# Low tiles filled by VectorE, one lane packed by ScalarE, new orders and weights in long runs, in a two-scan backbone layer on 8 cores

## The chip, the cores and the metric

The kernel runs on the 8 cores of one Trainium2 chip. Each core has TensorE (PE, matrix products; its weight loads are listed as PEld), VectorE (DVE), ScalarE (ACT), GpSimd (POOL) and SyncE (SP), which issues the transfers between HBM and the core's SBUF. The engines run their own instruction lists in order and wait for each other by semaphores. The metric is the time in microseconds of one execution on its slowest core, as a median of runs.

## What is computed

One layer over 2048 latent tokens and a prefix of 256 context tokens, width 1024. A conditioning vector gives shift, scale and gate rows by a product with `w_mod`. The normed and modulated tokens are projected by `w_in` into two head groups: four heads of a gated delta rule and four of gated linear attention. Each group is scanned in both directions over context and latent. After the scans come gated head norms, an output projection and a SwiGLU block. The part that matters here is the delta rule's chunk:

```python
silu_c = jax.nn.silu(c)
mod_x = (silu_c @ w_mod[layer] + b_mod[layer])[:, None, :]
...
decay = jnp.exp(jnp.where(incl, gc[..., :, None] - gc[..., None, :], -jnp.inf))
kb = k * beta[..., None]
lower = jnp.where(strict, jnp.einsum('bhnid,bhnjd->bhnij', kb, k) * decay, 0.0)
system = lower + jnp.eye(c, dtype=q.dtype)
sol = lax.linalg.triangular_solve(system, rhs, left_side=True, lower=True)
...
    v_new = u_n - jnp.einsum('bhck,bhkv->bhcv', w_n, s)
    s = s * gl_n[..., None, None] + jnp.einsum('bhck,bhcv->bhkv', kd_n, v_new)
```

## The kernel before

Each core owns 256 latent tokens, works in chunks of 128, and passes through three parts one after the other.

**Projection** (`stage_project`). SyncE issues `w_mod` in four pieces of 512 columns (L340, L347), the column vectors (L342), context and tables (L343, L344), then the first piece of the input weights (`load_w`, L337) and the small head vectors (L349, L350). A piece is a slice of columns out of a wider array, so one piece of `w_mod` (512 columns of 8 row blocks for each of the 128 partitions) lies in 8 runs of 2 KB for each partition, and the pieces of the input weights lie likewise. TensorE multiplies the four pieces by the conditioning vectors (L425, four passes of 16 products), ScalarE copies the resulting rows out (L606), exponentiates `a_log` (L603) and splits the first weights in two parts (L598); then the projection's products run (L467, L474).

**Mixers** (`stage_mixers`). Eleven steps, 0 to 10: two of context, seven of other cores' blocks, two of its own; in each, two lanes `d` = 0, 1, one for each direction. Before a step its system matrix has to be inverted. VectorE forms the system (L2058), its 32 x 32 blocks on the diagonal are packed (`pack`: by GpSimd at L1151 for the steps of groups 0 and 1, by ScalarE at L1700 for groups 2 and 3), transposed (`turn_blocks`, L2109), solved by 31 pairs of vector operations (L1171, L1174: group 0 by VectorE in portions called `few`, the other groups by GpSimd) and transposed back (`turn_solved`, L2120 and L2121). `GROUPS` holds the steps that are solved together: 0 to 2, 3 to 5, 6 to 8, 9 and 10. Then `spread` lays the solved blocks into the tiles of the inverse: four copies to the diagonal of `invT`, two to `low32` and two to `low64`, all by ScalarE (L1700; all tiles of these names appear as `low` and `invT` in the trace). TensorE and ScalarE then build the rest of the inverse in turns: `level_t4`, `level_xy4`, `level_t5`, `level_y5` (L1301 to L1331) are products, each followed by copies on ScalarE (`copy_t4` and so on, L1700).

The chain of states runs through the steps: `state_k` (TensorE, L1242), `residual` (VectorE, L2134), `solve` (TensorE), `new_v` (L2142), `update_a` (TensorE), `new_state_a` (L2151); a step ends with `turn_a` (L2163, L2166). The second state, `states_b`, is at L2085 to L2096.

**FFN** (`stage_ffn`). Output projection (L2569) and SwiGLU (L2601, L2615), from 887 us.

In the mixers the order of work on each engine is a list written out by hand: one call after the other in the blocks of TensorE, ScalarE, VectorE and GpSimd.

Of the kernel before, what the change touches and what calls it, by code (L numbers as in the profile page):

```python
# [15 lines left out]

# [16 lines left out]
D = 1024  # L33
# [3 lines left out]
HA = 4  # L37
# [195 lines left out]
def stage_project(nc, t, rec, ext, col, silu_c, sel, mod_sums, unit, first, early):  # L233
    with ExitStack() as ctx:
# [98 lines left out]
        def _(sp):  # L333
            def load_w(p):
                c0, c1 = W_PIECES[p]
                src = t["w_state"] if p < STATE_PIECES else t["w_own"]
                sp.dma_start(w_raw[W_GROUP[p]][:, :, 0:c1 - c0], src[:, :, c0:c1]).then_inc(w_in[p], 16)  # L337

            for g in range(3):
                sp.dma_start(wst[g][:, :, :], t["w_mod"][:, :, 512 * g:512 * g + 512]).then_inc(wmod_in[g], 16)  # L340
                if g == 0:
                    sp.dma_start(col[:, :], t["cols"]).then_inc(col_in, 16)  # L342
                    sp.dma_start(xt[:, :, :], x_at[0]).then_inc(x_in, 16)  # L343
                    sp.dma_start(tab[:, :, :], t["table"][:, 0:2 * P].rearrange("p (a b) -> p a b", a=2)).then_inc(tab_in, 16)  # L344

            sp.wait_ge(row_full, 1)
            sp.dma_start(wst[0][:, :, :], t["w_mod"][:, :, 3 * 512:4 * 512]).then_inc(wmod_in[0], 16)  # L347
# [675 lines left out]
def stage_mixers(nc, t, rec, ext, mod_sums, sel, unit, early, keep, wout_in, sums_halves, sums_in, outb, ends, z, z_in):  # L1023
    dirs = (0, 1)
    with ExitStack() as ctx:
# [57 lines left out]
        sysn_done, packed, inv_zero = sem("sysn_done"), sem("packed"), sem("inv_zero")  # L1083
        blocks_done, solved_zero, solved_one, solve_v, solve_p, turned_done = (
            sem("blocks_done"), sem("solved_zero"), sem("solved_one"), sem("solve_v"), sem("solve_p"), sem("turned_done"))
        inv_done, t4_full, t4_done, x4_full, x4_done, y4_full, y4_done, t5_full, t5_done, y5_full, y5_done = map(
# [58 lines left out]
        def pack_blocks(copy, d, n):  # L1145
# [6 lines left out]
            ins.then_inc(packed, 1)  # L1152
# [25 lines left out]
        def _(sp):  # L1178
# [39 lines left out]
            for d in dirs:  # L1218
                sp.wait_ge(y5_full[d], STEPS)
                sp.wait_ge(inv_done[d], STEPS)  # L1220
                sp.wait_ge(sys_done[d], STEPS)
                sp.wait_ge(qkd_done[d], TB)
# [14 lines left out]
        def _(pe):  # L1237
# [55 lines left out]
            def level_t4(d, m):  # L1293

                e, k = direction(m, d), mset(d, m)
                pe.wait_ge(inv_done[d], m + 1)
                wait(pe, t5_done[d], m)
# [133 lines left out]
            gates(0, 0)  # L1431
            key_products(0, 0)
            gate_rows(0, 0)
            gates(1, 0)
            update_b(0, 0)
            key_products(1, 0)
            gate_rows(1, 0)
            key_products(0, 1)
            gates(0, 1)
            update_b(1, 0)  # L1440
            gates(1, 1)
            both(gate_rows, 1)
            key_products(1, 1)
            update_b(0, 1)
            gates(0, 2)
            update_b(1, 1)
            gates(1, 2)
            gate_rows(0, 2)
            both(key_products, 2)
            gate_rows(1, 2)  # L1450
            gates(0, 3)
            key_products(0, 3)
            update_b(1, 2)
            update_b(0, 2)
            gates(1, 3)
            gate_rows(0, 3)
            key_products(1, 3)
            gate_rows(1, 3)
            gates(0, 4)
            update_b(0, 3)  # L1460
            gates(1, 4)
            key_products(0, 4)
            gate_rows(0, 4)
            key_products(1, 4)
            gates(0, 5)
            update_b(1, 3)
            gate_rows(1, 4)
            update_b(0, 4)
            gate_rows(0, 5)
            key_products(0, 5)  # L1470
            update_b(1, 4)
            gates(1, 5)
            key_products(1, 5)
            gate_rows(1, 5)
            both(gates, 6)
            key_products(1, 6)
            level_t4(1, 0)
            update_b(0, 5)
            level_t4(0, 0)
            level_xy4(1, 0)  # L1480
            update_b(1, 5)
            level_t5(1, 0)
            state_k(0, 0)
            gate_rows(1, 6)
            state_k(1, 0)
            level_xy4(0, 0)
            key_products(0, 6)
            level_t5(0, 0)
            gate_rows(0, 6)
            both(level_y5, 0)  # L1490
            level_t4(1, 1)
            level_t4(0, 1)
            solve(0, 0)
            update_b(0, 6)
            update_a(0, 0)
            level_xy4(0, 1)
            solve(1, 0)
            level_xy4(1, 1)
            update_b(1, 6)
            level_t5(0, 1)  # L1500
            update_a(1, 0)
            level_y5(0, 1)
            state_k(0, 1)
            level_t5(1, 1)
            both(gates, 7)
            level_t4(0, 2)
            level_y5(1, 1)
            gate_rows(1, 7)
            state_k(1, 1)
            level_xy4(0, 2)  # L1510
            key_products(1, 7)
            key_products(0, 7)
            solve(1, 1)
            solve(0, 1)
            update_a(1, 1)
            update_a(0, 1)
            level_t4(1, 2)
            gate_rows(0, 7)
            level_t5(0, 2)
            level_xy4(1, 2)  # L1520
            state_k(0, 2)
            level_y5(0, 2)
            update_b(0, 7)
            level_t5(1, 2)
            solve(0, 2)
            key_products(0, 8)
            update_a(0, 2)
            update_b(1, 7)
            key_products(1, 8)
            state_k(1, 2)  # L1530
            level_y5(1, 2)
            both(gates, 8)
            level_t4(0, 3)
            gate_rows(0, 8)
            solve(1, 2)
            gate_rows(1, 8)
            update_a(1, 2)
            level_xy4(0, 3)
            level_t4(1, 3)
            state_k(0, 3)  # L1540
            key_products(1, 9)
            level_t5(0, 3)
            level_xy4(1, 3)
            level_y5(0, 3)
            key_products(0, 9)
            both(update_b, 8)
            level_t4(0, 4)
            solve(0, 3)
            both(gates, 9)
            level_t5(1, 3)  # L1550
            level_xy4(0, 4)
            update_a(0, 3)
            level_y5(1, 3)
            level_t5(0, 4)
            state_k(1, 3)
            solve(1, 3)
            level_y5(0, 4)
            level_t4(1, 4)
            update_a(1, 3)
            level_xy4(1, 4)  # L1560
            gate_rows(1, 9)
            gate_rows(0, 9)
            state_k(0, 4)
            level_t4(0, 5)
            level_t5(1, 4)
            solve(0, 4)
            query_products(0, 9)
            update_a(0, 4)
            level_y5(1, 4)
            level_xy4(0, 5)  # L1570
            key_products(0, 10)
            state_k(1, 4)
            level_t4(1, 5)
            level_t5(0, 5)
            gates(0, 10)
            solve(1, 4)
            query_products(1, 9)
            gate_rows(0, 10)
            key_products(1, 10)
            level_y5(0, 5)  # L1580
            gates(1, 10)
            update_a(1, 4)
            level_xy4(1, 5)
            gate_rows(1, 10)
            state_k(0, 5)
            query_products(0, 10)
            solve(0, 5)
            query_products(1, 10)
            level_t5(1, 5)
            update_a(0, 5)  # L1590
            level_y5(1, 5)
# [4 lines left out]
            exponents(1, 9, 0)  # L1596
            exponents(0, 9, 0)
# [8 lines left out]
            level_y5(1, 6)  # L1606
            update_a(0, 6)
            level_t4(0, 7)
            state_k(1, 6)
            level_xy4(0, 7)  # L1610
            solve(1, 6)
            level_t4(1, 7)
            update_a(1, 6)
            level_t5(0, 7)
            level_xy4(1, 7)
            level_y5(0, 7)
            level_t5(1, 7)
            state_k(0, 7)
            level_y5(1, 7)
            solve(0, 7)  # L1620
            level_t4(1, 8)
            update_a(0, 7)
            state_k(1, 7)
            level_t4(0, 8)
            level_xy4(1, 8)
            solve(1, 7)
            level_xy4(0, 8)
            level_t5(1, 8)
            level_t5(0, 8)
            update_a(1, 7)  # L1630
            both(level_y5, 8)
            both(exponents, 9, 1)
            state_k(0, 8)
            exponents(1, 9, 2)
            exponents(0, 9, 2)
            exponents(1, 10, 0)
            exponents(0, 10, 0)
            solve(0, 8)
            level_t4(0, 9)
            update_a(0, 8)  # L1640
            level_t4(1, 9)
            level_xy4(0, 9)
            state_k(1, 8)
            level_t5(0, 9)
            level_xy4(1, 9)
            level_y5(0, 9)
            solve(1, 8)
            update_a(1, 8)
            level_t4(0, 10)
            level_t5(1, 9)  # L1650
            level_xy4(0, 10)
            level_y5(1, 9)
            both(state_k, 9)
            level_t4(1, 10)
            state_q(0, 9)
            level_xy4(1, 10)
            level_t5(0, 10)
            state_q(1, 9)
            solve(0, 9)
            level_t5(1, 10)  # L1660
            solve(1, 9)
            level_y5(1, 10)
            level_y5(0, 10)
            both(update_a, 9)
            exponents(1, 10, 1)
            out_a(0, 9)
            exponents(0, 10, 1)
            out_a(1, 9)
            both(scores, 9, 0)
            scores(0, 9, 1)  # L1670
            exponents(0, 10, 2)
            scores(1, 9, 1)
            scores(0, 9, 2)
            exponents(1, 10, 2)
            scores(1, 9, 2)
            both(scores, 9, 3)
            out_b(0, 9)
            update_b(0, 9)
            out_b(1, 9)
            update_b(1, 9)  # L1680
            state_k(0, 10)
# [3 lines left out]
            scores(1, 10, 0)  # L1685
            scores(1, 10, 1)
            state_k(1, 10)
            scores(1, 10, 2)
            both(state_q, 10)
            scores(0, 10, 3)  # L1690
            solve(0, 10)
            scores(1, 10, 3)
            solve(1, 10)
# [4 lines left out]
        def _(act):  # L1698
# [29 lines left out]
            def pack(d, n):  # L1728
                wait_to_pack(act, d, n)
                pack_blocks(copy, d, n)  # L1730

            def spread(d, m):

                e, k, u = direction(m, d), mset(d, m), place(m, d, 0)
# [6 lines left out]
                wait(act, t5_full[d], m)  # L1741
                by_head = lambda x, b: x[blk32(b), :, u:u + HA].rearrange("p c h -> p h c")
                for b in range(P // SUB):
                    copy(invT[d][m % 2][blk32(b), :, blk32(b)], by_head(by_rows(d, m), b))
# [1159 lines left out]
```

## Time and profile before

| | |
|---|---|
| median of 3 runs | 1137.5 us (1137.41 to 1143.3) |
| profiled execution | 1141.54 us, span 1139.7 us |
| spans of the 8 cores | 1123.6 to 1139.7 us, slowest core 3 |
| projection, mixers, FFN on core 3 | to 565, 565 to 887, from 887 us |
| busy share of TensorE, VectorE, ScalarE, GpSimd | 88%, 55%, 46%, 19% |

The shares are over the whole span and hide that the parts have different limits. The page's first part gives busy times; the timeline gives each instruction's start and the idle time before it with what ended it; the table by stretches gives busy time of each engine between two times.

### The profile page before, as it was taken

Reading aid. Unit: us, or ns where it says so; the run is one execution under the profiler, and the core shown is the slowest. Engines: PE = TensorE matmul, PEld = TensorE weight load, DVE = VectorE, ACT = ScalarE, POOL = GpSimd, SP = SyncE. Lnnn points to the kernel's source line nnn. Section 1 sums busy time; section 2 is a strip of 40 time slices with the busy share of each in tenths; the row PEclk is TensorE's granted clock in tenths of the full one; section 3 lists DMA queues with packets and bytes.
Section 4 is the critical chain, followed back from the end, with each engine's and each line's share of the span. In section 5 each row is a group of like instructions: output and inputs, shape, how many; then the busy total and the mean of one; then the engine's idle time right before and its main releaser. Section 6 shows DMA issues by size and latency. Waiting matters only on the chain. (4 is left out here: it accounts for less than half of the span.)

```text
span 1139.7 us, 19046 instructions; the slowest of 8 cores (1123.6 to 1139.7 us)
## 1 busy us (share of the span) xinstructions
PE 1001.0 (88%) x7266; PEld 878.3 (77%) x7266; DVE 631.7 (55%) x1361; ACT 526.7 (46%) x1109; POOL 220.9 (19%) x344
## 2 busy tenths in 40 slices
PE   3869999999999999998788498878898779999996
PEld 0168889899898988988677387767677539999995
DVE  0059564566655666335157758575558454545544
ACT  1164443443434434154244489978761334344342
POOL 0002202021020201202142183578442000000000
PEclk9979999999999999998888599999899889999998
DMA  8941524435254361537365254311132813545530
GB/s 240 270 146 43 181 67 165 137 105 195 57 176 130 108 199 56 195 112 261 115 202 163 103 150 132 97 54 56 57 134 90 281 50 106 209 167 192 196 129 37
DMA packets 67675, 158.58 MB, mean 139 GB/s; under 512 B 6753, under 2 KB 35201, under 8 KB 62466
## 3 DMA queue, kind: packets, MB, share of 16 engines
q1 hardware_dynamic: 67586, 157.38, 42.2%
q8 instruction: 58, 0.95, 0.4%
q14 instruction: 31, 0.25, 0.1%
HBM read 126.01 MB, written 31.34 MB: 138 GB/s over the span
## 5 line engine op out<-in xcount | busy, mean ns | idle before, releaser
L467 PE MATMUL acc<-h_hi,first_r 128*128 128x256 f32 x640 | 121.8, 291 | 3.6 <-DVE h_lo_r L744 3.6
L474 PE MATMUL acc<-w_hi_r,h_hi 128*128 128x512 f32 (+1 forms) x320 | 114.7, 358 | 0.0
L474 PE MATMUL acc<-w_hi_r,h_lo_r 128*128 128x512 f32 (+1 forms) x320 | 113.0, 353 | 0.0
L474 PE MATMUL acc<-w_lo_r,h_hi 128*128 128x512 f32 (+1 forms) x320 | 112.4, 351 | 0.0
L953 POOL TENSOR_TENSOR sq<-ytmp 128x512 f32<-128x512 f32 x20 | 23.3, 1163 | 451.8 <-ACT ytmp L620 451.6
L467 PEld LDWEIGHTS acc<-h_hi,first_r 128*128 128x128 f32 x640 | 104.1, 199 | 4.0 <-DVE h_lo_r L744 4.0
L2601 PE MATMUL ga<-h_hi,gu_hi 128*128 128x256 f32 x352 | 100.1, 284 | 4.0 <-DVE h_lo_r L2743 4.0
L2601 PE MATMUL ga<-h_lo_r,gu_hi 128*128 128x256 f32 x352 | 100.1, 284 | 0.0
L2601 PE MATMUL ga<-h_hi,first_r 128*128 128x256 f32 x352 | 99.9, 284 | 0.0
L620 ACT ACTIVATE ytmp<-ytmp 128x512 f32<-128x512 f32 x38 | 24.0, 632 | 158.7 <-DVE ytmp L814 158.7
L467 PE MATMUL acc<-h_hi,w_hi_r 128*128 128x256 f32 x320 | 91.7, 287 | 1.0 <-DVE w_lo_r L750 1.0
L467 PE MATMUL acc<-h_lo_r,first_r 128*128 128x256 f32 x320 | 92.6, 289 | 0.0
L467 PE MATMUL acc<-h_hi,w_lo_r 128*128 128x256 f32 x320 | 90.5, 283 | 0.0
L467 PE MATMUL acc<-h_lo_r,w_hi_r 128*128 128x256 f32 x320 | 90.4, 283 | 0.0
L766 DVE SCALAR_TENSOR_TENSOR mod_acc<-mod_w,silu_c,mod_acc 128x256 f32<-128x256 f32 x112 | 54.0, 482 | 33.7 <-DMA mod_w<-w_mod_rest 29.8
L2601 PEld LDWEIGHTS ga<-h_hi,gu_hi 128*128 128x128 f32 x352 | 67.5, 192 | 5.2 <-DVE h_lo_r L2743 4.4
L474 PEld LDWEIGHTS acc<-w_hi_r,h_hi 128*128 128x128 f32 x320 | 60.6, 189 | 10.3 <-issue 3.8
L2601 PEld LDWEIGHTS ga<-h_lo_r,gu_hi 128*128 128x128 f32 x352 | 67.2, 191 | 0.8
L2601 PEld LDWEIGHTS ga<-h_hi,first_r 128*128 128x128 f32 x352 | 67.2, 191 | 0.0
L474 PEld LDWEIGHTS acc<-w_hi_r,h_lo_r 128*128 128x128 f32 x320 | 60.4, 189 | 7.3
L474 PEld LDWEIGHTS acc<-w_lo_r,h_hi 128*128 128x128 f32 x320 | 60.7, 190 | 6.5
L809 DVE TENSOR_SCALAR ytmp<-acc,convc 128x256 f32<-128x256 f32 x76 | 33.2, 478 | 56.4 <-PE acc L467 56.4
(330 smaller groups left out, 2473.0 us busy)
## 6 DMA issues: line engine op xcount, KB each, us to landing
records<-recb SPq DMA_DIRECT2D x9, 2832.0 KB, 11.5
first<-w_gate_up SPq DMA_DIRECT2D x22, 1024.0 KB, 6.5
mod_w<-w_mod_rest SPq DMA_DIRECT2D x128, 128.0 KB, 2.2
rin<-records SPq DMA_DIRECT2D x22, 512.0 KB, 4.1
wd<-w_down SPq DMA_DIRECT2D x22, 512.0 KB, 4.2
xt<-x_chain SPq DMA_DIRECT2D x7, 1024.0 KB, 7.1
w_hi<-w_mod SPq DMA_DIRECT2D x3, 2048.0 KB, 19.3
first<-records SPq DMA_DIRECT2D x22, 256.0 KB, 4.5
```

What stands on the lines that cost most here:

```text
L467: mm = pe.matmul(a[:, c * BT:(c + 1) * BT], w[:, k, at], h[:, k, :], start=k == 0 and n == 0, stop=k == KD - 1 and n == 2)
L474: mm = pe.matmul(a[:, 0:GROUP_COLS[g]], h[:, k, tok], w[:, k, :], start=k == 0 and n == 0, stop=k == KD - 1 and n == 2)
L620: act.activation(y, y, ACT.Silu).then_inc(silu_done, 1)
L766: ins = dve.scalar_tensor_tensor(out=acc_c, in0=w, scalar=silu_c[:, 0, k:k + 1], in1=acc_c, op0=ALU.mult, op1=ALU.add)
L809: ins = dve.tensor_scalar(y, u, w, None, ALU.mult)
L953: pool.tensor_tensor(sq[:, i % 2, :], y, y, ALU.mult).then_inc(sq_raw, 1)
L2601: mm = pe.matmul(GA[2 * (f % 2) + m][:, 0:BT], w[:, m, k, :], h[:, k, :], start=k == 0 and n == 0, stop=k == KD - 1 and n == 2)
```

## The change

Four things are changed.

First, the four copies to `low32` and `low64` leave ScalarE's `spread` and become a function of VectorE, `spread_low`. It has a semaphore pair `low_done`, for which `level_t4`, the transposes of later groups and the last output loads wait beside `inv_done`.

```diff
+            def spread_low(d, m):
+                e, k, u = direction(m, d), mset(d, m), place(m, d, 0)
...
+                dve.wait_ge(turned_done, 2 * group_of(m) + 2)
+                wait(dve, t5_full[d], m)
+                block_of = lambda b: by_cols(d, m)[blk32(b), :, u:u + HA].rearrange("p c h -> p h c")
+                for p in range(2):
+                    lo = corner(e, p)[0]
+                    dve.tensor_copy(low32[k][blk32(lo), :, blk32(p)], block_of(lo))
+                for b in (2 * e, 2 * e + 1):
+                    ins = dve.tensor_copy(low64[k][blk32(b), :, blk32(b - 2 * e)], block_of(b))
+                ins.then_inc(low_done[d], 1)
...
                 for b in range(P // SUB):
-                    copy(invT[d][m % 2][blk32(b), :, blk32(b)], by_head(by_rows(d, m), b))
-                for p in range(2):
-                    lo = corner(e, p)[0]
-                    copy(low32[k][blk32(lo), :, blk32(p)], by_head(by_cols(d, m), lo))
-                for b in (2 * e, 2 * e + 1):
-                    ins = copy(low64[k][blk32(b), :, blk32(b - 2 * e)], by_head(by_cols(d, m), b))
+                    ins = copy(invT[d][m % 2][blk32(b), :, blk32(b)], by_rows(d, m)[blk32(b), :, u:u + HA].rearrange("p c h -> p h c"))
                 ins.then_inc(inv_done[d], 1)
```

Second, of group 0's packing lane 0 goes to ScalarE; GpSimd keeps lane 1 and both lanes of group 1. `packed` becomes one semaphore for each lane.

```diff
             for n in GROUPS[0]:
-                both(pack, n)
+                pack(1, n)
             for n in GROUPS[1]:
                 both(pack, n)
```

Third, the lists of TensorE, ScalarE and VectorE in the mixers are written anew. The rows below are the programs' own, the line numbers of the new one being up to 18 higher.

VectorE from the first group's transposes to the first residuals, in the kernel before (`turned_rows`, `turned_cols` are the transposes, `sring` the system, `state_b` the second state, `blocks` the transpose of the packed blocks):

```order
L2120 STREAM_TRANSPOSE turned_rows<-solved 128x1024
L2121 STREAM_TRANSPOSE turned_cols<-solved 128x1024
L2058 SCALAR_TENSOR_TENSOR sring<-bank_k,first,decay 128x128 x4
L2085 SCALAR_TENSOR_TENSOR state_b<-state_b,gb,bank_c 128x128 x4
L2094 COPY_PREDICATED first<-sel_mask,state_b 128x256
L2096 COPY_PREDICATED state_b<-sel_mask,first 128x256
L2047 TENSOR_TENSOR first<-first 128x256
L2050 TENSOR_TENSOR first<-first 128x4
L2058 SCALAR_TENSOR_TENSOR sring<-bank_k,first,decay 128x128 x4
```

and in the new one:

```order
L2123 STREAM_TRANSPOSE turned_rows<-solved 128x1024
L2124 STREAM_TRANSPOSE turned_cols<-solved 128x1024
L2059 SCALAR_TENSOR_TENSOR sring<-bank_k,first,decay 128x128 x4
L2048 TENSOR_TENSOR first<-first 128x256
L2051 TENSOR_TENSOR first<-first 128x4
L2136 COPY low<-turned_rows 32x4x32 x2
L2138 COPY low<-turned_rows 32x4x32 x2
L2086 SCALAR_TENSOR_TENSOR state_b<-state_b,gb,bank_c 128x128 x4
L2095 COPY_PREDICATED first<-sel_mask,state_b 128x256
L2097 COPY_PREDICATED state_b<-sel_mask,first 128x256
L2111 STREAM_TRANSPOSE blocks<-blocks_in 128x1024
```

One system, one `states_b` and one scaling of keys (L2047, L2050) have moved ahead of the transposes, and eight low copies, of which four are shown, have come between them and the residuals.

ScalarE behind the transposes of group 2, in the kernel before (`invT` is the diagonal, `low` the low tiles, `corner` the level copies):

```order
L1700 ACTIVATE invT<-turned_rows 32x4x32 x4
L1700 ACTIVATE low<-turned_cols 32x4x32 x4
L1700 ACTIVATE invT<-turned_rows 32x4x32 x4
L1700 ACTIVATE low<-turned_cols 32x4x32 x4
L1700 ACTIVATE corner<-bank_i 32x4x32 x4
L1700 ACTIVATE low<-bank_i 32x4x32
```

and in the new one:

```order
L1699 ACTIVATE invT<-turned_rows 32x4x32 x4
L1699 ACTIVATE invT_odd<-turned_rows 32x4x32 x4
L1699 ACTIVATE invT<-turned_rows 32x4x32 x4
L1699 ACTIVATE corner<-bank_i 32x4x32 x2
L1699 ACTIVATE invT_odd<-turned_rows 32x4x32 x4
L1699 ACTIVATE low<-bank_i 32x4x32
```

The first level copy stood behind 16 spread copies of step 6; it now stands behind 12, of which four are the diagonal of step 7.

Fourth, the host lays each piece of `w_mod` and of the input weights as an array of its own, in one run for each partition. A piece of `w_mod` is 16 KB in a run; the eight pieces of the input weights are 16, 9.7 or 8 KB. The sizes and the order of the transfers stay.

```diff
             def load_w(p):
                 c0, c1 = W_PIECES[p]
-                src = t["w_state"] if p < STATE_PIECES else t["w_own"]
-                sp.dma_start(w_raw[W_GROUP[p]][:, :, 0:c1 - c0], src[:, :, c0:c1]).then_inc(w_in[p], 16)
+                sp.dma_start(w_raw[W_GROUP[p]][:, :, 0:c1 - c0], t[f"w_piece{p}"]).then_inc(w_in[p], 16)
...
-                sp.dma_start(wst[g][:, :, :], t["w_mod"][:, :, 512 * g:512 * g + 512]).then_inc(wmod_in[g], 16)
+                sp.dma_start(wst[g][:, :, :], t["w_mod"][g]).then_inc(wmod_in[g], 16)
...
-        "w_mod": by_partition(i["w_mod"][0][:, :2 * D]), "w_gate_up": gate_up, "cols": np.concatenate([column(a) for a in cols], 1),
+        "w_mod": np.stack([by_partition(i["w_mod"][0][:, 512 * g:512 * g + 512]) for g in range(4)]), "w_gate_up": gate_up, "cols": np.concatenate([column(a) for a in cols], 1),
```

## Rows read from the trace of the kernel before

**Rows 1.** Page: busy us, share of the span and number of instructions, by engine.

```profile
PE 1001.0 (88%) x7266; PEld 878.3 (77%) x7266; DVE 631.7 (55%) x1361; ACT 526.7 (46%) x1109; POOL 220.9 (19%) x344
```

**Rows 2.** Timeline, start: start us, duration, engine, line, output<-inputs, count, idle before.

```profile
19.42 8.82 PE L425 MATMUL acc<-w_hi,silu_c 128*2 128x512 f32 x16 [19.42 <-DVE silu_c L723]
...
32.97 8.73 PE L425 MATMUL acc<-w_hi,silu_c 128*2 128x512 f32 x16 [4.72 <-DMA w_hi<-w_mod]
...
48.40 7.03 PE L425 MATMUL acc<-w_hi,silu_c 128*2 128x512 f32 x16
...
53.80 0.21 ACT L603 ACTIVATE nega<-nega 128x8 f32<-128x8 f32 x1 [30.05 <-DMA nega<-a_log]
...
68.39 0.58 PE L467 MATMUL acc<-h_hi,first_r 128*128 128x256 f32 x1 [3.60 <-DVE h_lo_r L744]
```

**Rows 3.** Transfers from 2 to 28.5 us, all queues.

```profile
DMA packets 3336, 6.83 MB, mean 258 GB/s; under 512 B 213, under 2 KB 341, under 8 KB 3336
```

**Rows 4.** Transfers from 960 to 990 us: GB/s in 40 slices.

```profile
GB/s 464 382 404 360 22 0 0 0 0 71 153 426 453 426 404 186 0 0 0 0 0 109 355 432 459 404 339 0 0 0 0 44 87 377 464 382 404 339 22 0
```

**Rows 5.** Stretches: length, busy of PE, PEld, DVE, ACT, POOL; PE clock, DMA, GB/s.

```profile
300.00:560.00 260.00, 249.92 (x1677) 229.30 (x1675) 135.80 (x297) 105.27 (x168) 29.34 (x30) 0.99 0.44 147
601.30:641.50 40.20, 21.89 (x150) 18.92 (x148) 34.32 (x108) 12.63 (x48) 7.08 (x16) 0.78 0.57 181
690.00:710.60 20.60, 16.86 (x180) 15.09 (x180) 15.91 (x46) 19.17 (x58) 3.28 (x9) 1.00 0.44 131
710.60:734.90 24.30, 21.06 (x239) 18.86 (x240) 13.00 (x38) 22.04 (x63) 10.14 (x21) 1.00 0.39 110
734.90:755.10 20.20, 19.31 (x206) 17.81 (x207) 15.52 (x43) 17.95 (x54) 18.16 (x27) 1.00 0.19 55
755.10:777.30 22.20, 16.40 (x134) 13.20 (x132) 17.39 (x38) 15.08 (x40) 15.65 (x34) 0.77 0.17 49
777.30:835.30 58.00, 46.61 (x530) 39.52 (x531) 31.57 (x73) 48.10 (x127) 39.46 (x57) 0.94 0.19 56
```

**Rows 6.** The low tiles' instructions, 565 to 887: ns min/median/max, first and last start.

```profile
L1700 ACT ACTIVATE low<-turned_cols x72: 410/422/433, 646.9 to 828.7; 32x128 f32<-32x128 f32 x72
L1700 ACT ACTIVATE low<-turned_rows x16: 410/419/432, 643.5 to 834.4; 32x128 f32<-32x128 f32 x16
```

**Rows 7.** Three lines of VectorE over the span: ns min/median/max.

```profile
L784 DVE CAST sel_mask<-gks x1: 171/171/171, 68.3 to 68.3; 128x15 int8<-128x15 f32 x1
L728 DVE TENSOR_SCALAR xt<-xt,rstd x18: 746/750/754, 23.8 to 421.1; 128x1024 f32<-128x1024 f32 x18
L2166 DVE SCALAR_TENSOR_TENSOR saved_fwd<-run_a,picks,saved_fwd x8: 745/1010/1212, 688.2 to 832.8; 128x512 f32<-128x512 f32 x8
```

**Rows 8.** Timeline of VectorE in the mixers: start, duration, idle before and its releaser.

```profile
638.60 1.25 DVE L2120 STREAM_TRANSPOSE turned_rows<-solved 128x1024 f32<-128x1024 f32 x1
...
651.83 0.61 DVE L2085 SCALAR_TENSOR_TENSOR state_b<-state_b,gb,bank_c 128x128 f32<-128x128 f32 x2 [4.02 <-PE bank_c L1289]
...
656.29 0.87 DVE L2134 SCALAR_TENSOR_TENSOR resid<-bank_c,first,rin 128x128 f32<-128x128 f32 x3 [1.69 <-PE bank_c L1242]
...
794.49 1.13 DVE L2134 SCALAR_TENSOR_TENSOR resid<-bank_c,first,rin 128x128 f32<-128x128 f32 x4 [0.18 <-PE bank_c L1242]
...
801.34 1.13 DVE L2134 SCALAR_TENSOR_TENSOR resid<-bank_c,first,rin 128x128 f32<-128x128 f32 x4 [1.25 <-PE bank_c L1242]
...
809.75 1.24 DVE L2120 STREAM_TRANSPOSE turned_rows<-solved 128x1024 f32<-128x1024 f32 x1
...
812.79 1.09 DVE L2134 SCALAR_TENSOR_TENSOR resid<-bank_c,first,rin 128x128 f32<-128x128 f32 x4
...
824.18 1.13 DVE L2134 SCALAR_TENSOR_TENSOR resid<-bank_c,first,rin 128x128 f32<-128x128 f32 x4 [4.91 <-PE bank_c L1242]
...
835.29 2.16 DVE L2134 SCALAR_TENSOR_TENSOR resid<-bank_c,first,rin 128x128 f32<-128x128 f32 x8 [1.32 <-PE bank_c L1242]
```

More of the change, by code:

```diff
@@ L17 @@
+import itertools
 import itertools
@@ L1502, in _ @@
+            state_k(0, 1)
+            solve(1, 1)
             level_y5(0, 1)
-            state_k(0, 1)
-            level_t5(1, 1)
-            both(gates, 7)
             level_t4(0, 2)
-            level_y5(1, 1)
+            gates(0, 7)
+            solve(0, 1)
+            level_xy4(0, 2)
+            gate_rows(0, 7)
+            gates(1, 7)
+            both(update_a, 1)
             gate_rows(1, 7)
-            state_k(1, 1)
-            level_xy4(0, 2)
+            level_t4(1, 2)
+            level_t5(0, 2)
@@ L1511, in _ @@
             key_products(1, 7)
[L1512 to L1519, printed above, removed]
             level_xy4(1, 2)
+            level_y5(0, 2)
+            level_t5(1, 2)
+            key_products(0, 8)
             state_k(0, 2)
[L1522 to L1524 removed]
+            both(update_b, 7)
@@ L1548, in _ @@
-            solve(0, 3)
-            both(gates, 9)
-            level_t5(1, 3)
+            level_t5(1, 3)
+            key_products(0, 9)
+            solve(0, 3)
+            level_y5(1, 3)
+            level_t4(0, 4)
+            update_a(0, 3)
+            update_b(1, 8)
+            key_products(1, 9)
             level_xy4(0, 4)
-            update_a(0, 3)
-            level_y5(1, 3)
+            state_k(1, 3)
             level_t5(0, 4)
-            state_k(1, 3)
+            gates(0, 9)
@@ L1853, in _ @@
             copy_y5(0, 0)
-            decays(0, 6)
-            both(copy_t4, 1)
-            copy_y5(1, 0)
+            copy_t4(1, 1)
+            copy_t4(0, 1)
             decays(1, 6)
-            copy_x4(0, 1)
+            copy_y4(0, 1)
+            both(copy_x4, 1)
+            spread(0, 2)
             copy_y4(1, 1)
-            copy_x4(1, 1)
-            copy_y4(0, 1)
+            copy_t5(1, 1)
+            spread(1, 2)
+            copy_y5(1, 1)
             copy_t5(0, 1)
-            spread(0, 2)
+            pack(0, 6)
@@ L2225, in _ @@
             turn_blocks(0)
+            few(9)
+            sums(1, 3)
             few(1)
             sums(0, 3)
+            decayed_k(1, 3)
             few(2)
-            sums(1, 3)
+            system(1, 3)
             decayed_k(0, 3)
+            few(4)
+            system(0, 3)
+            few(3)
+            sums(0, 4)
+            few(5)
+            system(0, 4)
+            few(1)
+            states_b(3)
             few(2)
-            both(system, 3)
+            decayed_k(0, 4)
```

649 lines of the change are left out of this document (333 added, 316 removed).

## Prediction

> **What bounds the kernel now.** I read the page's busy times first [rows 1]: no engine but TensorE is near full over the whole span, so an average says nothing about an edit that takes work from ScalarE (46%) and gives it to VectorE (55%). The program has three parts, and the change touches the first part's start and the whole second part. The projection is TensorE's: 249.9 us busy of 260 between 300 and 560 [rows 5]. Nothing there can shrink but its start, so I read that next.
>
> At the start the reader should follow TensorE's four modulation passes of 16 matmuls [rows 2]. The first begins at 19.42, set free by the vector that needs the small column transfer, which is queued behind the first 2 MB of w_mod. It lasts 8.82. The second begins at 32.97 after waiting 4.72 for its own 2 MB. The third follows without a gap and the fourth starts at 48.40 and lasts 7.03, so it ends at 55.4. On ScalarE the exponential of a_log comes at 53.80, after a 30.05 us wait for a tiny transfer that stands behind 11.7 MB on the same queue (five transfers of 2 MB, the context's 1 MB and small ones); behind it come the copies of the modulation rows and the split of the first weights, and the projection's first matmul is at 68.39. So two things hold the start together, the queue and four passes. Is the queue at its limit? It moved 258 GB/s in packets under 8 KB [rows 3]; the FFN's weights, which lie in 8 KB runs, come in bursts that reach 464 [rows 4].
>
> In the mixers (565 to 887) I read the stretches cut at lane 0's residuals, which mark the chain's steps [rows 5, 8]. Steps 2 to 5 take 20.6, 24.3, 20.2 and 22.2 us, 87.3 in all. In them ScalarE is busy 19.17+22.04+17.95+15.08 = 74.2 us (85%), VectorE 15.91+13.00+15.52+17.39 = 61.8 (71%). What would the bare chain need? Step 7 shows one lane undisturbed: 794.49 to 801.34, 6.85 us. Twice that and two rows of 0.75 that end a step, with what lies between, is 15.2 to 16. So steps 2 to 5 carry some 23 us of work that is in the chain's way, and ScalarE is the busiest.
>
> **The start.** The bytes are the same and the order on SyncE's queue is the same; only the runs become 16 KB (9.7 or 8 KB for a few pieces) where they were 2 KB. Suppose the queue's rate rises by a factor r. What ends the wait for a transfer is then (time − 2)/r + 2, the queue starting at 2 us. With r = 1.3 the first pass starts at 15.4 and ends at 24.2, the second pass's weights are there at 25.8, and 25.8 + 8.73 + 7.03 + 7.03 = 48.6, against 55.4: −7. The small a_log transfer then comes at 41.9, and is no new bound. With r = 1.15 it is −3.7; with 1.6, 413 GB/s, −11. With r = 1 it is 0. The FFN's bursts are short and the cores are less in step there, so I take **−7, from 0 to −12**. Weight pieces later in the projection lie under TensorE's work, whose stretch is 96% busy; I cost them at nothing, at most −2 inside that range.
>
> The rows give 258 GB/s for the 2 KB runs and no other size with the same load from eight cores. The Trainium skill ("DMA: Bandwidth & Descriptors", Specifications) says that transfers reach line rate from 512 B on, and puts a core's share of HBM at about 358 GB/s; by that rule 2 KB runs lose nothing and this term would be 0. That it would be 0 is the second rival below; the FFN's bursts [rows 4], above that share, speak for the longer run.
>
> **The low tiles.** ScalarE loses 88 copies, 72 of 0.422 and 16 of 0.419 [rows 6], 37.1 us, or 1.7 for each of 22 lane-steps. VectorE gains 88 copies of the same 32x128 shape. The trace has none on VectorE. Below: one-source rows of 15 and 1024 elements take 0.171 and 0.746 [rows 7], which puts 128 elements at 0.235, 0.94 for four. Above: beside GpSimd's solves VectorE's own rows stretch; the carry's L2166 has a median of 1.010, where the best of the eight is 0.745. GpSimd is busy 18.16 of 20.2 us in step 4 [rows 5]. Adding that 0.27 to each copy gives 0.5, and the largest stretch, 0.47, gives 0.7, 2.8 for four. I take 0.43, **1.7 for four**, nearer to the low end than to 0.7, since GpSimd is at work in part of the steps only.
>
> Steps 2 to 5 hold eight of these spreads: ScalarE falls to 74.2 − 13.5 = 60.7, VectorE rises to 61.8 + 13.6 = 75.4. So the busiest engine doesn't get less busy at my price; it changes its name. What is gained is latency: on ScalarE the low copies stand in a row ahead of the five level copies that TensorE waits for, on VectorE they run beside ScalarE's diagonal. VectorE at the 90% that ScalarE reaches from 710.6 to 734.9 gives 75.4/0.9 = 84, −3.5; at the low price (69.3) 77, −10. Freed gates and packs add a little. I take **−5, from +2 to −14**.
>
> In steps 6 to 8 (58 us from 777.3 to 835.3) VectorE is only half busy [rows 5], so the copies have room. Residual (0,8) at 812.79 stood behind the two transposes that begin at 809.75; it now stands ahead of them, −3, and these come 1.1 later. Residual (1,8) at 824.18 waited 4.91 for a product that TensorE keeps behind the two level starts of step 9, and these wait for 16 copies on ScalarE, 6.9 us; now 8 on ScalarE (3.4) beside 8 on VectorE, −3. Against it, the spreads of step 6 now precede the group-3 transpose on VectorE, +3 for GpSimd's last solve. **−4, from 0 to −9** (the floor of three steps, 48, is 10 lower).
>
> **The way to the first residual.** From 638.60, the first group's transposes, to 656.29, the first residual, there are 17.7 us, with a 4.02 wait at 651.83 for a TensorE product that the new order puts ahead of the levels. Behind the transposes now stand one system, one scaling, two spreads (3.4), a state and the transpose of blocks: about 11.6 with the transposes' own 3.1. The system, state and scaling that left, 3.9, now stand before the transposes, where VectorE is 34.3 busy of 40.2 [rows 5]. 17.7 − 11.6 − 3.9 = 2.2 gain. Packing lane 0 of the first group on ScalarE, 12 copies of 0.42, about 5 us, relieves GpSimd and ends earlier by some 2; it delays the decays of step 1 by 1.7 each, and system (·,1) on VectorE behind them, covered by the other lane. **−4, from +2 to −9.** The tail behind step 9 I cost at 0, ±3: its rows trade places and lose nothing but two spreads' low copies.
>
> **Sum.** −7 −5 −4 −4 = −20. The profiled execution took 1141.5 us (span 1139.7); its median is 1137.5, 4.0 lower. So 1121.5 on the profiled scale, **1117.5** as a median.
>
> **The rivals.** *First, VectorE becomes the bound.* If a copy beside GpSimd costs 0.65 to 0.7, a spread is 2.6 to 2.8, VectorE needs 61.8 + 8·2.7 = 83.4 in steps 2 to 5, and at 90% busy that is 92.7, +5. The same copies beside the solves of steps 0, 1 and 6 to 9 add some +4, and GpSimd's solves, each beside some 30 of them and held up by 0.2 each time, end 6 later, where the transposes then wait. Mixers +15, start −7: 1137.5 + 8 = 1145.5, slower. It decides from about 2.1 us a spread, where 61.8 + 8·2.1 = 78.6 is 90% of the old 87.3. For it: the stretched rows [rows 7]. Against: VectorE's idle time is largest where the last six spreads stand.
>
> The Trainium skill ("SBUF — State Buffer", Who interferes with whom) says that copies on VectorE with both ends in SBUF can take the ports that it shares with GpSimd for a whole instruction, and that the later one blocks fully. The stretch of L2166 agrees in kind, but that row is not such a copy, and no run here shows the copy.
>
> *Second, the runs' length is not the limit:* start 0, the rest as forecast, 1124.5. *Third, everything pays:* copies at 0.235, the chain near its floor, −12 −12 −7 −5, 1101.5. *Fourth, the steps are paced by GpSimd's groups:* a step cannot begin before its group's solve, and ScalarE's gain is handed back at the transposes of groups 2 and 3; mixers −6 instead of −13, 1124.5. The transposes at 809.75 show no wait for GpSimd [rows 8], which speaks against it.
>
> **How the numbers follow.** Forecast with its own range, 1108 to 1124: 0.45. Second and fourth rival, which meet at 1124.5 alone and at about 1131.5 together: 0.27. Third: 0.11. First: 0.10, with 0.07 for a milder form near 1137. The range that holds 8 in 10 is 1099 to 1134: it leaves out the first rival's two forms (0.17) and a little at the low end. 0.5% is 5.7 us, about what a measurement here can tell from no change, so "same" is 1131.8 to 1143.2. "Same" takes the milder form and most of the two rivals together; faster 0.77, same 0.13, slower 0.10.
>
> **What would show it.** First projection matmul near 61, with the queue's rate above 330 GB/s; 68 says the second rival. VectorE's low copies at 0.3 to 0.45 mean; above 0.55 says the first. The first residual near 656 − 7 − 4 = 645, steps 2 to 5 at 82 in sum, steps 6 to 8 at 54. ScalarE's idle time should rise by about the 30 us that it loses on balance. If steps 2 to 5 stay at 87 with VectorE's waits now at the transposes for GpSimd, the fourth holds. Wrong altogether would be a chain in which VectorE's rows follow each other without gaps and TensorE waits for it at the levels.

## The result, and the profile after

The changed kernel took 1130.06 us (median of 18 runs), the kernel before in the same runs 1141.63: a ratio of 0.9909, interval 0.9888 to 0.9931. Later, with some of the experiments below, the same kernel was measured again, at 0.9839 (0.9795 to 0.9883). The forecast was 0.9824, with a range of its own from 1108 to 1124 us. So the sign held and, by the first and larger measurement, half of the size: some 10 us of a forecast 20, outside that range. A ratio compares only executions in which no die ran at a lower clock than the other. In these the changed kernel took 1129.5 us in the mean in the first measurement and 1128.2 in the second, the kernel before some 1140 and 1145. So most of what parts the two ratios lies in the kernel before, and why is not shown.

From the page of the changed kernel's slowest core, now core 0, the busy times as in [rows 1]:

```profile
PE 1010.1 (90%) x7266; PEld 886.2 (79%) x7266; DVE 672.3 (60%) x1449; ACT 494.8 (44%) x1033; POOL 217.0 (19%) x332
```

ScalarE lost 31.9 us and VectorE gained 40.6. That says what moved and not what it was worth, so I cut both profiled executions into stages: the start of the first projection product, of the first mixer product and of the output projection (L2569 in the kernel before, some 12 us after the FFN's first product), on each of the eight cores.

| mean of 8 cores, us | before | changed | difference |
|---|---|---|---|
| to the first projection product | 67.4 | 56.4 | −10.9 |
| projection | 491.6 | 492.8 | +1.2 |
| mixers | 331.9 | 328.7 | −3.2 |
| FFN to the end | 240.1 | 240.3 | +0.2 |

The start gave more than forecast, the mixers a quarter of their −13. In one execution the projection's length differs by up to 13 us between the cores (487 to 500 in the changed kernel), and the metric is the slowest: core 0, at 500, ended at 1125.8 where the mean is 1118.2.

The start, timeline of core 0 in the changed kernel, to be set against [rows 2] (SPq is SyncE issuing a transfer):

```profile
11.08 0.21 ACT L556 ACTIVATE silu_c<-col 128x16 f32<-128x16 f32 x1 [9.06 <-DMA col<-cols]
...
12.06 9.65 PE L425 MATMUL acc<-w_hi,silu_c 128*2 128x512 f32 x16 [12.06 <-DVE silu_c L723]
...
21.74 0.33 SPq L347 DMA_DIRECT2D w_hi<-w_mod  x1
21.86 7.03 PE L425 MATMUL acc<-w_hi,silu_c 128*2 128x512 f32 x16 [0.15 <-DMA w_hi<-w_mod]
...
23.29 0.63 SPq L350 DMA_DIRECT2D nega<-a_log  x1
...
35.60 7.03 PE L425 MATMUL acc<-w_hi,silu_c 128*2 128x512 f32 x16
...
40.56 0.21 ACT L603 ACTIVATE nega<-nega 128x8 f32<-128x8 f32 x1 [23.86 <-DMA nega<-a_log]
...
42.10 3.60 ACT L598 ACTIVATE first_r<-first 128x4096 fp32r<-128x4096 f32 x1
...
45.61 0.57 ACT L606 ACTIVATE ytmp<-acc 2x512 f32<-2x512 f32 x1
...
46.23 1.15 PE L492 MATMUL norm<-unit,ytmp 2*128 2x2 f32 x16 [2.58 <-ACT ytmp L606]
...
55.15 0.58 PE L467 MATMUL acc<-h_hi,first_r 128*128 128x256 f32 x1 [3.60 <-DVE h_lo_r L744]
```

And in the kernel before, core 3, the rows that [rows 2] leaves out:

```profile
28.28 0.54 SPq L347 DMA_DIRECT2D w_hi<-w_mod  x1
...
40.72 3.54 SPq L350 DMA_DIRECT2D nega<-a_log  x1
...
55.34 3.60 ACT L598 ACTIVATE first_r<-first 128x4096 fp32r<-128x4096 f32 x1
...
58.86 0.57 ACT L606 ACTIVATE ytmp<-acc 2x512 f32<-2x512 f32 x1
...
59.48 1.14 PE L492 MATMUL norm<-unit,ytmp 2*128 2x2 f32 x16 [3.02 <-ACT ytmp L606]
```

The four passes now follow each other with a gap of 0.15 us, and the first begins 7.4 us earlier. But the passes don't end the start. The exponential of `a_log` (L603) still waits for its transfer, to 40.56; behind it stand three row copies, the split of the first weights (L598) and only then the copy of the fourth row (45.61), whose pass had ended at 42.6. From the exponential to the first projection product there are 14.59 us here and 14.59 in [rows 2], and 14.6 to 14.8 on all eight cores of both executions. In the mean of the cores the exponential came at 52.7 and comes at 41.7: that is the whole 10.9.

The transfers of the same first 26.5 us, as in [rows 3]:

```profile
DMA packets 1043, 8.35 MB, mean 315 GB/s; under 512 B 224, under 2 KB 352, under 8 KB 608
```

In the mixers I cut at the residuals again, on every core:

| mean of 8 cores, us | before | changed | difference | forecast |
|---|---|---|---|---|
| mixers' begin to the first residual | 88.2 | 79.9 | −8.3 | −4 |
| steps 0 and 1, to residual (0,2) | 34.0 | 37.8 | +3.8 | none |
| steps 2 to 5 | 87.5 | 80.8 | −6.7 | −5 |
| steps 6 to 8 | 57.7 | 65.6 | +7.9 | −4 |
| residual 9 to the output projection | 64.4 | 64.5 | +0.1 | 0 |

So two of the parts gained 15 us, more than forecast, and the steps 0, 1 and 6 to 8 gave 12 of them back. The table by stretches of core 0, columns as in [rows 5], first steps 2 to 5, then steps 6 to 8:

```profile
671.20:753.00 81.80, 73.23 (x736) 64.64 (x736) 70.58 (x188) 61.24 (x177) 42.40 (x77) 0.94 0.31 92
```

```profile
753.00:819.40 66.40, 51.68 (x531) 44.56 (x529) 51.28 (x108) 32.45 (x90) 48.45 (x67) 0.82 0.17 49
```

In the last three steps VectorE is busy 51.3 us where it was 31.6 on the slowest core before. The low copies of eight lane-steps lie in them and take 19.8 us, so those of one lane-step cost 2.5 us there and not 1.7. The eight of steps 2 to 5 cost 1.4 each, the six ahead of them 2.1. The low copies of the changed kernel by line and shape (count, busy, mean ns; idle before):

```profile
L2138 DVE COPY low<-turned_cols 32x128 f32<-32x128 f32 x36 | 19.0, 528 | 0.5
L2136 DVE COPY low<-turned_cols 32x128 f32<-32x128 f32 x36 | 15.6, 434 | 4.7 <-PE bank_i L1325 4.3
L2138 DVE COPY low<-turned_rows 32x128 f32<-32x128 f32 x8 | 4.5, 564 | 0.1
L2136 DVE COPY low<-turned_rows 32x128 f32<-32x128 f32 x8 | 4.4, 548 | 0.2
```

43.5 us for 88 is 0.49 each, near the 0.43 that was taken and between the prediction's two signs, 0.45 and 0.55. The mean hides more than one price. VectorE's timeline at the end of step 5, in steps 6 and 7 and at the end of step 8, where `resid` is the residual and the first `v_dec` after it new_v:

```profile
743.91 0.56 DVE L2136 COPY low<-turned_cols 32x128 f32<-32x128 f32 x2
744.49 0.55 DVE L2138 COPY low<-turned_cols 32x128 f32<-32x128 f32 x2
...
753.02 1.11 DVE L2152 SCALAR_TENSOR_TENSOR resid<-bank_c,first,rin 128x128 f32<-128x128 f32 x4
754.06 0.90 DVE L2136 COPY low<-turned_cols 32x128 f32<-32x128 f32 x2
754.97 1.23 DVE L2138 COPY low<-turned_cols 32x128 f32<-32x128 f32 x2
756.23 1.28 DVE L2136 COPY low<-turned_cols 32x128 f32<-32x128 f32 x2
757.53 1.33 DVE L2138 COPY low<-turned_cols 32x128 f32<-32x128 f32 x2
758.90 0.69 DVE L2160 TENSOR_TENSOR v_dec<-bank_c,first 128x512 f32<-128x512 f32 x1
...
776.87 1.12 DVE L2152 SCALAR_TENSOR_TENSOR resid<-bank_c,first,rin 128x128 f32<-128x128 f32 x4 [0.22 <-PE bank_c L1244]
...
779.68 0.69 DVE L2160 TENSOR_TENSOR v_dec<-bank_c,first 128x512 f32<-128x512 f32 x1 [0.39 <-PE bank_c L1244]
...
808.62 2.56 DVE L2138 COPY low<-turned_cols 32x128 f32<-32x128 f32 x2
811.21 1.12 DVE L2169 SCALAR_TENSOR_TENSOR run_a<-run_a,first,bank_c 128x128 f32<-128x128 f32 x4
...
817.38 1.96 DVE L2138 COPY low<-turned_rows 32x128 f32<-32x128 f32 x2
819.38 2.16 DVE L2152 SCALAR_TENSOR_TENSOR resid<-bank_c,first,rin 128x128 f32<-128x128 f32 x8
```

GpSimd at the same times:

```profile
755.52 0.55 POOL L1172 TENSOR_TENSOR first<-blocks,solved 128x192 f32<-128x192 f32 x1
756.16 0.59 POOL L1175 TENSOR_TENSOR solved<-solved,first 128x192 f32<-128x192 f32 x1
756.82 0.57 POOL L1172 TENSOR_TENSOR first<-blocks,solved 128x207 f32<-128x207 f32 x1
757.47 0.60 POOL L1175 TENSOR_TENSOR solved<-solved,first 128x207 f32<-128x207 f32 x1
...
808.55 2.51 POOL L1141 TENSOR_TENSOR kring<-ext_in,sring 64x512 f32<-64x512 f32 x2
```

At 744 GpSimd's solve has not begun (it starts at 748.13) and a copy takes 0.28 us. From 755 on GpSimd starts an instruction every 0.65 us and VectorE ends a copy every 0.65 us; at 808.6 GpSimd's instructions last 1.26 each and so do the copies. VectorE gets one copy done for each instruction of GpSimd. GpSimd pays nothing that shows: each of its three solves lasts 38 to 40 us on every core, in the kernel before and in the changed one. And these copies stand in VectorE's list between a residual and its new_v, or right ahead of a state or residual, with the chain behind them: from residual (0,6) to its new_v there are 5.9 us with eight copies between, in step 7, where none stands there, 2.8.

### The profile page after: what moved, and what is told of

The parts are those of the page before. It is cut to its first block and busy times, and to the rows that moved or that the text cites. A ratio compares the mean times of both kernels' runs of the same rounds, so it can differ in the third digit from the quotient of the medians.

```text
span 1125.8 us, 19071 instructions; the slowest of 8 cores (1111.5 to 1125.8 us)
## 1 busy us (share of the span) xinstructions
PE 1010.1 (90%) x7266; PEld 886.2 (79%) x7266; DVE 672.3 (60%) x1449; ACT 494.8 (44%) x1033; POOL 217.0 (19%) x332
```

## The experiments

Two theories for steps 6 to 8. **Theory 1:** the copies, held up beside GpSimd and ahead of the chain. **Theory 2:** the new orders, in which TensorE has level products between a residual and its solve.

**The long runs alone** (the kernel before with the weights laid out anew; of the edit, the first pieces of `w_mod`):

```diff
-                sp.dma_start(wst[g][:, :, :], t["w_mod"][:, :, 512 * g:512 * g + 512]).then_inc(wmod_in[g], 16)
+                sp.dma_start(wst[g][:, :, :], t["w_mod"][g]).then_inc(wmod_in[g], 16)
```

> The kernel before with the weights laid in long runs and nothing else. Theory (the long runs gave all of the start and nothing else, the mixers nearly nothing): first projection matmul at 55 to 58 us as in the changed kernel, the mixers' length as before (327 to 335 us), time about 11 us below the kernel before, so no slower than the changed kernel by more than 3. Rival (the layout also speeds or slows the later projection, through other weight pieces or the granted clock): projection from first matmul to the mixers 5 us off the 491.6 mean of before, time 6 or 16 us below.

Ratio 0.9877 (0.9831 to 0.9922). First product at 57.4, projection 491.3, mixers 331.8 in the mean of the cores: the start's 10 us and nothing else. So most of the change's gain is the layout's, and the mixers as rewritten give 3 us more.

**ScalarE takes the low tiles back from step 6 on:**

```diff
             def spread_low(d, m):
+                if m >= 6:
+                    return
...
             spread(0, 6)
+            low_act(0, 6)
+            spread(1, 6)
+            low_act(1, 6)
+            copy_t4(0, 6)
             spread(0, 7)
-            spread(1, 6)
-            copy_t4(0, 6)
```

> The changed kernel, but the low tiles of steps 6 to 10 are filled by ScalarE again; steps 0 to 5 stay on VectorE. Theory 1 (VectorE's copies, held up beside GpSimd's solve and standing ahead of new_v, new_state and residual, cost steps 6 to 8 their loss): steps 6 to 8 fall from 66 to 56-59 us, time 6 to 9 us below the changed kernel. Theory 2 (TensorE's and ScalarE's new orders cost it): steps 6 to 8 stay at 63 to 68, or grow since ScalarE has 20 copies more, time within 3 us or slower.

Ratio 0.9931 (0.9897 to 0.9965); mixers 334.2, steps 6 to 8 at 68.7 on core 0. That is the outcome foretold for theory 2, but neither theory is shown by it: the copies' cost on VectorE is gone (busy 30.9 us of the 68.7), and the time came back as waiting for ScalarE. Who waited longest on TensorE in those steps (core 0; us, times, longest):

```profile
PE bank_i L1313 <- ACT corner L1699: 5.4, 4, 4.2
PE bank_i L1304 <- issue: 4.4, 3, 2.6
```

L1304 is the level's start, which needs the low tiles, L1313 the next level. The page names no releaser for the three waits of L1304; each ends 0.10 us after a low copy on ScalarE. Taking the copies off VectorE at this place only puts them ahead of the levels on ScalarE.

**The same copies in another instruction form**, all 88 as a sum over an axis of length one:

```diff
+            one_by_one = lambda to, what: dve.tensor_reduce(to, what.rearrange("p h (c o) -> p h c o", o=1), AX.X, ALU.add)
...
-                    dve.tensor_copy(low32[k][blk32(lo), :, blk32(p)], block_of(lo))
+                    one_by_one(low32[k][blk32(lo), :, blk32(p)], block_of(lo))
```

> The changed kernel, with each of VectorE's 88 low copies made by a sum over an axis of length one, which gives the same values in another instruction form. If the plain copy loses its time to ports shared with GpSimd: copies at 0.25 to 0.35 us also beside GpSimd's solves where the plain ones took 0.45 to 0.73, steps 6 to 8 shorter by 6 to 8 us, steps 2 to 5 by 2 to 4, time 8 to 12 below the changed kernel. If the copies are slow for another reason (32 partitions, strides, the order): the same 0.6 beside GpSimd and no difference in time.

Ratio 0.9815 (0.9762 to 0.9867), mixers 319.5. The rows of the low tiles on VectorE, core 7 (ns min/median/max):

```profile
L2126 DVE TENSOR_REDUCE low<-turned_cols x72: 324/364/400, 636.6 to 807.6; 32x128 f32<-32x128 f32 x72
L2126 DVE TENSOR_REDUCE low<-turned_rows x16: 359/368/375, 631.7 to 813.5; 32x128 f32<-32x128 f32 x16
```

Nothing stretches. The same places of VectorE's list as above, core 0, where the eight copies of step 7 and the four before residual 9 now take 3.0 and 1.5:

```profile
747.94 1.11 DVE L2154 SCALAR_TENSOR_TENSOR resid<-bank_c,first,rin 128x128 f32<-128x128 f32 x4
748.98 3.01 DVE L2126 TENSOR_REDUCE low<-turned_cols 32x128 f32<-32x128 f32 x8
752.02 0.69 DVE L2162 TENSOR_TENSOR v_dec<-bank_c,first 128x512 f32<-128x512 f32 x1
...
803.74 1.54 DVE L2126 TENSOR_REDUCE low<-turned_rows 32x128 f32<-32x128 f32 x4
```

Steps 6 to 8 take 57.4 us instead of 66.4 on core 0 (58.4 instead of 65.6 in the mean) with every order as in the changed kernel, so theory 1 holds. For theory 2 nothing of the loss is left: these steps are as long as in the kernel before, 57.7. Steps 2 to 5 stay at 81.7: that a part of the loss would come back there was wrong, and the prices say why. Four sums take 1.5 us, and there four plain copies took no more; eight lane-steps at 2.5 and the six early ones at 2.1 come to 8 and 4 us above the sums, and steps 6 to 8 gain 7.2, steps 0 and 1 3.3. GpSimd's solves still last 38 to 40 us, so it is not a faster GpSimd that gives the time back. The form of the instruction is the only difference, and this is the fastest version of all.

**The sum from step 6 on, and up to step 5**, to place the loss:

```diff
-            one_by_one = lambda to, what: dve.tensor_reduce(
+            one_by_one = lambda to, what, m: dve.tensor_copy(to, what) if m < 6 else dve.tensor_reduce(
```

> The changed kernel, steps 6 to 10 alone with the sum in place of the copy, steps 0 to 5 with plain copies. If the copies lose their time in steps 6 to 8 only: steps 6 to 8 at 57 to 60 us, mixers 319 to 322, the time of the version with all 88 sums within 3. If half the loss is in steps 0 to 5: mixers 324.

> The changed kernel, steps 0 to 5 alone with the sum, steps 6 to 10 with plain copies. If the loss lies in steps 6 to 8: these stay at 65 to 67 us, mixers 326 to 329, time within 3 of the changed kernel. If it lies early: mixers 322 or less.

Ratios 0.9841 (0.9704 to 0.9978) and 0.9855 (0.9742 to 0.9969), too wide for the question; the stages answer it. Late sums: steps 6 to 8 at 58.7 in the mean, mixers 323.8. Early sums, in the mean of cores 4 to 7: steps 6 to 8 at 65.6, mixers 325.3, with steps 0 and 1 at 34.3 instead of 37.8. So some 5 of the mixers' nine us go with the steps from 6 on and some 3 or 4 with those before, nearly all of them with steps 0 and 1, where GpSimd solves group 1. "Late only" was wrong by that half.

**The move with the old orders**, as plain copies and as sums (each put at the first place of VectorE's old list at which no engine comes to wait for itself in a circle; the choice of places is mine):

```diff
             residual(0, 4)
+            spread_low(0, 5)
...
             residual(1, 4)
+            spread_low(1, 5)
```

> The old orders on all engines and the old packing, with the long runs, and only the low copies moved to VectorE as plain copies, each put at the first place in VectorE's old list from which nothing waits for itself. Theory 1 (what a plain copy costs beside GpSimd decides): copies at 0.45 to 0.6 in the mean, mixers 328 to 335 us as in the changed kernel, time 9 to 14 below the kernel before. Theory 2 (the new orders carry the gain in steps 0 to 5): mixers 333 to 340, worse than with the copies on ScalarE (331.8).

> As the last, with each copy written as a sum over an axis of length one. Theory 1 (the move of the copies is the gain, once they don't stretch): copies at 0.36, mixers 320 to 326, time 15 to 21 below the kernel before. Theory 2 (the new orders are the gain): mixers 329 to 333, no better than with the copies on ScalarE.

Ratios 1.0345 (1.0219 to 1.047) and 1.025 (1.0131 to 1.037): slower than any theory had it. With plain copies the mixers take 379.3, with sums 371.0 and steps 2 to 5 103.4, with VectorE busy for 73.4 of them (core 2). TensorE's longest wait in the sums' trace, core 2, from 660 to 845 us:

```profile
PE bank_i L1303 <- issue: 25.8, 14, 3.4
```

That is the level's start, 14 times. The page names no releaser, but each of these waits ends 0.10 us after a low sum on VectorE: the level waits for tiles that stand behind chain work in VectorE's list, while in TensorE's list the chain's next product stands behind the level. Each list waits for the other's row. The copies' form had the smaller part in it (8 us of mixers).

**The new orders with all low tiles on ScalarE:**

> The new orders, packing and long runs, with all 88 low copies on ScalarE, each behind its spread or behind the level copy that it waits for. If the orders alone carry the gain: mixers 322 to 330. If the orders and the move belong together (the old order with the move had 369): mixers 334 to 345, since ScalarE is again 70 to 90% busy and the new list puts other work ahead of the levels; time above the changed kernel by 5 to 15.

```diff
             def spread_low(d, m):
+                return
...
             copy_t5(0, 0)
+            low_act(0, 1)
```

Ratio 1.0008 (0.997 to 1.0047), some 19 us above the changed kernel, more than expected; mixers 346.5, with first products at 57.5. By part, beside the version with all sums:

| mean of 8 cores, us | before | all sums | all on ScalarE |
|---|---|---|---|
| mixers' begin to the first residual | 88.2 | 79.1 | 79.0 |
| steps 0 and 1 | 34.0 | 34.5 | 42.9 |
| steps 2 to 5 | 87.5 | 81.9 | 89.6 |
| steps 6 to 8 | 57.7 | 58.4 | 68.5 |

The gain up to the first residual is there without the move, so it belongs to the new orders and the packing, which no run parts from each other. Behind it neither half of the mixers' change works without the other: the move in the old orders, with sums and at the places I chose, costs 39 us of mixers (371.0 against 331.8), the new orders without the move 15, both together gain 3, and 12 once the copies don't stretch.

**Three kernels once more on one chip**, the changed one, the long runs alone and all sums:

> The changed kernel unaltered, beside the two that follow on the same chip. If what the changed kernel gains is the start alone, its time equals that of the long runs alone within 3 us; if the mixers' 3 us count, it is 2 to 4 below.

> The kernel before with the long runs alone, again. From the mean stages of the first look: 10.5 us below the kernel before, 2 to 3 above the changed kernel.

> The changed kernel with all 88 copies as sums over an axis of length one, again. By the stages of the first look 9 us below the changed kernel; if the first ratio was luck of the chip, within 4.

0.9839 (0.9795 to 0.9883), 0.9868 (0.9823 to 0.9913), 0.9778 (0.9734 to 0.9822); mixers 329.4, 331.0, 321.0. The changed kernel and the long runs alone can't be told apart by time; the sums stand 7 us below the changed kernel by ratio, 8.4 by mixers. The mixers repeat to about 1.5 us, the ratios of the changed kernel don't.

## Why the prediction had the sign and not the size

**The start, −7: mis-sized, −10.9, and on another path.** That the runs' length matters held (e1). The path did not: the prediction ended the start with the four passes, and the rows end it with the `a_log` transfer, on every core, before and after. It had that transfer's arrival at 41.9 (41.7 in the mean of the cores) and called it "no new bound"; from 53.80 that is −11.9, so by its own number it would have been closer. No run moves this transfer alone. It came earlier by its issue: behind the first pass SyncE takes from 21.74 to 23.9 for the four issues that end with it, where it took from 28.28 to 44.3.

The model scaled every arrival by one rate, r = 1.3. The rate rose by 1.22 only (315 over 258; its sign was above 330), which by its formula is −5. But the column transfer, which starts the first pass, came at 11.08 instead of 18.45. Added up from the rates in the transfer view's slices of 0.66 us, some 4.1 MB had moved when it came before (25 slices) and some 2.6 MB now (13 or 14): what changed is how much moved ahead of it, besides the speed. SyncE's list differs too: its first six issues end at 3.8 us; in the kernel before the sixth ended at 18.0. So one rate for all arrivals was too simple, and that −7 stands near −10.9 is in part luck. The Trainium skill ("DMA: Bandwidth & Descriptors", Specifications), by which 512 B is enough for line rate, would have given 0; the measured start says otherwise for 2 KB runs with this load.

**Steps 2 to 5, −5: right in size** (−6.7 in the mean), and partly right in reason. VectorE became the busier engine there (70.6 us against ScalarE's 61.2) and paid 1.4 us a spread, not 1.7. Nor is it the bound: with the sums these steps did not change. That ScalarE's relief is what counts is borne out by e11: with the copies back on ScalarE they take 89.6.

**The way to the first residual, −4: mis-sized, −8.3.** The direction held, and e11 gives it to the new orders and the packing.

**Steps 0 and 1: a term put at nothing.** They lost 3.8, and with sums in place of the copies 0.5. The forecast had priced copies beside GpSimd here, but only in its first rival.

**Steps 6 to 8, −4: this step failed, at +7.9** (+6.5 to +9.1 on the eight cores). It said "VectorE is only half busy, so the copies have room". Free time on an engine is no room for a row that stands ahead of the chain in its list. VectorE's share was low in these steps because it waits for TensorE there; the copies put between a residual and its new_v, or right ahead of a state, were paid nearly in full (8 us above the sums' price, 7.2 us of time). And the price at this very place is the high one, since GpSimd solves group 3 during steps 6 and 7 and scales the own blocks at the end of step 8. The mean of 0.43 was taken over all places, while GpSimd's hours and the chain's tightest steps coincide. The first rival had the high price, 0.65 to 0.7 a copy, and had it at steps 0, 1 and 6 to 9 too, with some +4. There its mechanism was right and too small: 3.8 and 7.9 more than before. But it put the greater cost into steps 2 to 5, as a matter of VectorE's total, "it decides from about 2.1 us a spread", and there a spread cost 1.4 and the steps gained. What decided was the place. Its further loss, GpSimd's solves ending 6 later, is not in the rows: they last 38 to 40 us in all these kernels. Even without the stretch the −4 does not appear: with sums steps 6 to 8 take 58.4, 0.7 more than before. Why the gain foreseen from the new order there stayed out is open.

The second rival, no gain from the runs, is out by e1. The fourth, a pace set by GpSimd's groups, is out too: from 625 to 835 us no row of VectorE, TensorE or ScalarE waits for GpSimd on any core of the changed kernel, and with sums the orders, groups and packing are the same and the mixers take 9 us less. The kernel with the sums comes out at the forecast's −20 (−19.7 in the mean of the cores' spans, 1131.0 to 1111.3): −10 for the start, −12.4 for the mixers and +2 in the projection. That is luck in good part: of the mixers' 12.4 some 9 lie ahead of the first residual, where 4 were forecast, and none in steps 6 to 8.

What stays open: the projection's length differs by 13 us between cores in one execution. It goes with the granted clock: from the first to the last projection product that is, in the mean and as a share of full speed, 0.980 and 0.981 on the two longest (500 and 498 us, cores 0 and 4) and 0.993 on the two shortest (488 and 487). By these shares, an estimate, some 6 of the 13 us are the clock's own. What makes it fall on one core and not on another is not shown. Of the 18 us of the second measurement most is not luck of the slowest core: over its executions the mean of the eight cores fell by 15, from 1134.1 to 1118.9.

## What to carry to other kernels

Price a moved instruction at the place where it will stand: what runs on the neighbouring engine then, and which rows of the chain stand behind it in its new list; an engine's idle share answers neither. When plain copies on VectorE must run beside GpSimd, look at their durations in the trace for multiples of GpSimd's instruction time, and try another instruction form before another place. A small transfer that starts a chain is delayed by all that moves ahead of it and by its own late issue, so count bytes until it lands, not the mean rate. And follow the chain to its end before calling a late arrival no bound.

## What the runs showed of the hardware

- A 32x128 f32 copy from SBUF to SBUF on VectorE took 0.28 us while GpSimd stood still, 0.65 beside a solve whose instructions follow every 0.65, and 1.28 beside instructions of 1.26. The Trainium skill ("SBUF — State Buffer", Who interferes with whom) says that such copies lock a pair of ports that both engines share, the later one waiting for the whole instruction; the trace agrees, and shows that the wait is paid anew for each copy.
- The same data moved by a sum over an axis of length one took 0.36 with or without GpSimd, at most 0.40 in 88. That page's list has reductions among what never contends; the rows agree.
- With 16 KB runs in place of 2 KB SyncE had issued its first six transfers by 3.8 us instead of 18.0, a 40 KB transfer behind 2 MB landed 9.9 us after its issue instead of 17.0, and the first projection product came 10 to 11 us earlier (e1 and the changed kernel).
